# Seven-product steps of a matrix product keep their four weight differences in the ring of raw weights

### What is the reference?

```python
def conv_ffn(h, w_up, conv_w, conv_b, w_down):
    u = causal_dwconv(h @ w_up, conv_w, conv_b)
    gate, val = jnp.split(u, 2, axis=-1)
    return (jax.nn.gelu(gate) * val) @ w_down        # (256 x 5632) @ (5632 x 2048)

def reference(x, ...):
    for l in range(DEPTH):                           # DEPTH = 2
        x = x + mixer(rmsnorm(x, norm_mix[l]))
        x = x + conv_ffn(rmsnorm(x, norm_ffn[l]), ffn_w_up[l], ffn_conv_w[l], ffn_conv_b[l], ffn_w_down[l])
    return x
```

### What was edited?

The four differences are written over raw blocks in the two ring slots of the pair, after the high and low parts of the raw blocks have been made. `shared_made` now counts once for each fast step, and the loads that reuse the two slots wait for the split of the differences. Blocks 2 and 3 of `shared_hi` and `shared_lo` change places. `shared_w` is left as scratch for the additions at the end of a column block.

```diff
--- before.py
+++ after.py
@@ -466,6 +466,8 @@
                             put(ph.n_up + 2 * j + half - 1)
             if l:
                 for i, (j, half, p, _) in enumerate(DOWN_CHUNKS):
+                    if i >= RING and DOWN_CHUNKS[i - RING][3]:
+                        sp.wait_ge(shared_split, 2 * (DOWN_FAST.index((i - RING) // 2 * 2) + 1))
                     load(w_down[l], ph.q_down, i, slice((2 * j + half) * NB, (2 * j + half + 1) * NB), p)
                     if i in (0, 8):
                         fetch(ph.m_down - 2 + i // 8)
@@ -623,9 +625,9 @@
             act_f(w_hi[:, s, 1, :], raw[:, s, 1, :], ACT.Copy).then_inc(hi_ready, 1)
             if k:
                 eng.wait_ge(shared_used, k)
+            eng.wait_ge(shared_made, k + 1)
             for e in range(2):
-                eng.wait_ge(shared_made, 2 * k + e + 1)
-                act_f(shared_hi[:, 2 * e:2 * e + 2, :], shared_w[:, 2 * e:2 * e + 2, :], ACT.Copy).then_inc(shared_rounded, 1)
+                act_f(shared_hi[:, 2 * e:2 * e + 2, :], raw[:, s - 1:s + 1, e, :], ACT.Copy).then_inc(shared_rounded, 1)
 
         def copy_first(j):
 
@@ -1013,8 +1015,8 @@
             product(seven, fold(1), shared(1), first, last)
             product(five, x(1, 0), shared(0), first, last)
             pe.wait_ge(shared_split, 2 * k + 2)
-            product(six, fold(0), shared(2), first, last)
-            product(left + 1, x(1, 1), shared(3), False, False).then_inc(shared_used, 1)
+            product(six, fold(0), shared(3), first, last)
+            product(left + 1, x(1, 1), shared(2), False, False).then_inc(shared_used, 1)
 
         def chunk_values(q, c, bank, first, last):
 
@@ -1473,30 +1475,22 @@
             tt(fold_lo[:, :, lo:hi, :], sums[g][:, 0:3, :, :], fold_hi[:, :, lo:hi, :].bitcast(F32), ALU.subtract).then_inc(sums_lo, 1)
             tt(fold_first(1, g), sums[g][:, 3, :, :], fold_first(0, g).bitcast(F32), ALU.subtract).then_inc(sums_lo, 1)
 
-        def shared_sums(k, q, c):
-
-            s, turn = c % RING, q + c // RING
-            for u in range(2):
-                eng.wait_ge(landed[s + u], 16 * (turn + 1))
-            if k:
-                eng.wait_ge(shared_split, 2 * k)
-            if k == FAST:
-                eng.wait_ge(shared_added, 1)
-            tt(shared_w[:, 0:2, :], raw[:, s + 1, :, :], raw[:, s:s + 2, 0, :], ALU.subtract).then_inc(shared_made, 1)
-            eng.wait_ge(shared_made, 2 * k + 1)
-            step(tt(shared_w[:, 2, :], raw[:, s + 1, 1, :], shared_w[:, 0, :], ALU.subtract))
-            step.sync()
-            tt(shared_w[:, 3, :], raw[:, s, 1, :], shared_w[:, 2, :], ALU.subtract).then_inc(shared_made, 1)
-
         def shared_lows(k, q, c):
 
             s, turn = c % RING, q + c // RING
             eng.wait_ge(hi_ready, RING * turn + s + 1)
+            eng.wait_ge(lo_ready, RING * turn + s)
+            step(tt(raw[:, s - 1:s + 1, 0, :], raw[:, s, :, :], raw[:, s - 1:s + 1, 0, :], ALU.subtract))
             tt(w_lo[:, s, 1, :], raw[:, s, 1, :], w_hi[:, s, 1, :].bitcast(F32), ALU.subtract).then_inc(lo_ready, 1)
+            eng.wait_ge(lo_ready, RING * turn + s + 1)
+            step.sync()
+            step(tt(raw[:, s, 1, :], raw[:, s, 1, :], raw[:, s - 1, 0, :], ALU.subtract))
+            step.sync()
+            tt(raw[:, s - 1, 1, :], raw[:, s - 1, 1, :], raw[:, s, 1, :], ALU.subtract).then_inc(shared_made, 1)
             for e in range(2):
                 eng.wait_ge(shared_rounded, 2 * k + e + 1)
                 two = slice(2 * e, 2 * e + 2)
-                tt(shared_lo[:, two, :], shared_w[:, two, :], shared_hi[:, two, :].bitcast(F32), ALU.subtract).then_inc(shared_split, 1)
+                tt(shared_lo[:, two, :], raw[:, s - 1:s + 1, e, :], shared_hi[:, two, :].bitcast(F32), ALU.subtract).then_inc(shared_split, 1)
 
         def add_shared(j, part):
 
@@ -1951,8 +1945,6 @@
             step.base, step.n = 0, entered + (PAIRS - 1) * per_pair
             if l:
                 for i, (j, half, p, fast) in enumerate(DOWN_CHUNKS):
-                    if fast and half == 0:
-                        shared_sums(DOWN_FAST.index(i), ph.q_down, i)
                     if fast and half:
                         shared_lows(DOWN_FAST.index(i - 1), ph.q_down, i)
                     else:
```

### What does the profiler show before the change?

One profiled execution on the slowest core, in us unless ns is written; L12 is line 12 of the kernel. 1 busy time (PEld: TensorE's weight loads), 2 busy tenths in 40 slices (PEclk: granted clock), 3 DMA queues, 4 the chain that ended last, 5 costly groups with the idle time before them and its releaser, 6 DMA issues.

```text
span 2187.7 us, 28800 instructions
## 1 busy us (share of the span) xinstructions
PE 2181.4 (100%) x9944; PEld 1817.8 (83%) x9944; DVE 1522.8 (70%) x1965; ACT 1222.5 (56%) x1555; POOL 16.6 (1%) x48
## 2 busy tenths in 40 slices
PE   9999999999999999999999999999999999999999
PEld 8888888888888888888888888888888888888887
DVE  7877766777767676555566676566767676769875
ACT  6654445566666665444455465456666666655553
POOL 2000000000000000000000000000000000000000
PEclk9999999999999999999999999999999999999999
DMA  8766667777787777666676787577777878776674
GB/s 275 220 214 200 203 209 225 227 243 245 235 250 231 249 232 251 205 207 207 210 243 196 238 266 241 185 230 230 233 248 231 253 231 251 231 251 212 232 247 155
DMA packets 269346, 500.02 MB, mean 229 GB/s; under 512 B 18928, under 2 KB 56832, under 8 KB 269136
## 3 DMA queue, kind: packets, MB, share of 16 engines
q1 hardware_dynamic: 267408, 492.78, 71.4%
q0 software_dynamic: 1424, 5.60, 0.7%
q10 hardware_dynamic: 432, 0.56, 0.1%
HBM read 457.15 MB, written 41.71 MB: 228 GB/s over the span
## 4 chain that ended last, share of the span: by engine, by line
PE 98%; DVE 1%; DMA 0%; ACT 0%; issue 0%; DVEq 0%
PE ps L1029 21%; PE ps L1031 21%; PE ps L1030 21%; PE ps L974 8%; PE ps L975 8%; PE ps L976 8%; PE ps L951 5%; PE ps L955 3%; PE ps L986 1%; PE ps L987 1%; PE ps L985 1%; PE ps L1077 0%; PE ps L1124 0%; PE ps L1053 0%; DMA x_res<-x_t 0%; DVE w_lo L1282 0%
## 5 line engine op out<-in xcount | busy, mean ns | idle before, releaser
L1282 DVE TENSOR_TENSOR w_lo<-raw,w_hi 128x1024 fp32r<-128x1024 f32 x772 | 938.6, 1223 | 569.9 <-ACT w_hi L558 556.0
L558 ACT ACTIVATE w_hi<-raw 128x1024 fp32r<-128x1024 f32 x772 | 809.5, 1057 | 664.5 <-PE ps L1031 325.1
L1029 PE MATMUL ps<-w_hi,xs 128*128 128x512 f32 x2048 | 798.8, 390 | 0.3 <-DVE w_lo L1282 0.3
L1030 PE MATMUL ps<-w_lo,xs 128*128 128x512 f32 x2048 | 796.8, 389 | 0.0
L1031 PE MATMUL ps<-w_hi,xs 128*128 128x512 f32 x2048 | 796.8, 389 | 0.0
L1029 PEld LDWEIGHTS ps<-w_hi,xs 128*128 128x128 f32 x2048 | 384.5, 188 | 80.2 <-DVE w_lo L1282 1.0
L1031 PEld LDWEIGHTS ps<-w_hi,xs 128*128 128x128 f32 x2048 | 384.5, 188 | 80.0
L1030 PEld LDWEIGHTS ps<-w_lo,xs 128*128 128x128 f32 x2048 | 384.6, 188 | 79.3
L974 PE MATMUL ps<-w_hi,act 128*128 128x512 f32 x728 | 283.5, 389 | 0.1
L976 PE MATMUL ps<-w_hi,act 128*128 128x512 f32 x728 | 283.3, 389 | 0.0
L975 PE MATMUL ps<-w_lo,act 128*128 128x512 f32 x728 | 283.2, 389 | 0.0
(11 more groups left out here) (250 smaller groups left out, 1328.8 us busy)
## 6 DMA issues: line engine op xcount, KB each, us to landing
raw<-w_up SPq DMA_DIRECT2D x352, 512.0 KB, 4.4
raw<-w_in SPq DMA_DIRECT2D x191, 512.0 KB, 4.6
raw<-w_down SPq DMA_DIRECT2D x176, 512.0 KB, 4.6
turn_line<-cross SPq DMA_DIRECT2D x284, 128.0 KB, 2.5
h<-turn_line SPq DMA_DIRECT2D x71, 512.0 KB, 6.0
raw<-w_out SPq DMA_DIRECT2D x64, 512.0 KB, 4.7
prob_line<-probs_t SPq DMA_DIRECT2D x12, 192.0 KB, 3.5
probs<-prob_line SPq DMA_DIRECT2D x3, 768.0 KB, 6.2
```

What stands on the lines that cost most here:

```text
L558: act_f(w_hi[:, s, :, :], raw[:, s, :, :], ACT.Copy).then_inc(hi_ready, 1)
L1029: mm(out, x_hi, w_hi[:, s, u, :], start=first and u == 0, stop=False)
L1030: mm(out, x_hi, w_lo[:, s, u, :], start=False, stop=False)
L1282: tt(w_lo[:, s, :, :], raw[:, s, :, :], w_hi[:, s, :, :].bitcast(F32), ALU.subtract).then_inc(lo_ready, 1)
```

### How long did it take before?

| | |
|---|---|
| median of 3 runs | 2189.91 us (2189.83 to 2190.12) |
| profiled execution: its time, its span | 2189.59 us, 2187.7 us |
| TensorE matmul busy | 2181.4 us (100%) |
| VectorE busy | 1522.8 us (70%) |
| ScalarE busy | 1222.5 us (56%) |
| granted TensorE clock | 1.00 |
| DMA from HBM and to it | 229 GB/s mean |

### What was predicted before the run?

TensorE, never idle in this stage, was taken as the bound, its work unchanged; first-column-block delays of 2, 4.5 and 7 us by the third to fifth fast steps, about 7 us in sum, gave 2197 us, range 2192 to 2202.

### Did it help?

The kernel now needs 1.2% more time.

The changed kernel takes 2216.51 us (median of 4, 2214.88 to 2218.59) against 2189.87 us before: the ratio is 1.0122, 95% interval 1.0109 to 1.0136. That is 26.6 us slower. The direction was forecast, the size was not: 2197 us were predicted, at most 2202.

What follows compares the result with a forecast made beforehand.

Steps and rivals of the forecast that it cites:

- The other end that was considered: First column block: paired loads land in some 4 us, loop 11.4 us, last step 3.5 us late, 2193.4 us; "same" had 0.26.
- The start of the first fast step: First column block: landing about 1 us later, chain 0.6 us longer; second step's low parts at 2017.7, in time for 2018.3.
- The length of the loop: First column block: slot reload cycle of 12.6 us against 10.1 of TensorE; third to fifth steps 2, 4.5, 7 us late.
- The landing term: Within the first column block's slot reload cycle: landing of both loads of a fast pair, put at 5.25 us.
- The second column block: Two plain pairs lie between fast ones, 15.5 us of TensorE, so the slot reload cycle was claimed to fit there.

### Why was the prediction wrong in size?

**What was right.** The change leaves TensorE's work as it is and holds two slots of a four-slot ring longer; in the first column block, where every fast step reuses the slots of the fast step before, this closes a loop longer than TensorE's 10.2 us. With nothing but that hold added to the kernel before, in the first block alone, it took 7.6 us more (2197.55 against 2189.99 us), near the 7 us forecast for the whole change. That nearness is in part luck: the forecast was worked out for the new order of the work, this kernel has the old one, and with the new order the block lost 13.3 us. The other end that was considered, loads that land in 4 us once they are alone, did not come. The pair was not alone: VectorE makes the low parts of the plain pair right behind the split, and their reloads left behind the held ones, all four at 2035.6, 2036.1, 2036.8 and 2038.4 us; the pair landed 5.8 us behind its issue. The DMA queues stood idle before and were full behind (changed kernel; columns as in the earlier trace rows, DMA share next to last):

```profile
2034.00:2036.00 2.00, 1.48 (x6) 1.24 (x7) 2.00 (x3) 2.00 (x4) 0.00 (x0) 1.00 0.00 0
2038.00:2043.00 5.00, 5.00 (x23) 4.15 (x23) 2.02 (x3) 1.69 (x2) 0.00 (x0) 1.00 0.97 340
```

**The main cause of the outcome.** Reloads wait until the differences are split and no longer until the raw low parts are made. That hold alone, in both blocks and with the old order of the work, costs 14.9 us of the 26.6 (2204.88 us). With the new order and the differences in a buffer of their own, releasing the slots when the differences are made brings the kernel to 2196.36 us, and holding them until the split to 2216.70 us: 20.3 us for the hold between these two points. The new order counts too, but through the same loop: with the slots held until the split it adds 11.8 us (2216.70 against 2204.88 us), since the differences now come later; with the early release at most 6.4 us are left. The new order with no held slot at all was not run. Writing in place shows no cost of its own: 2216.70 us without it, 2216.51 with it. SyncE's queue says the same in the changed kernel (waits from 2000 to 2172 us; the first line is new against before):

```profile
SPq L373 <- DVE shared_lo L1493: 69.8, 10, 7.9
SPq L373 <- DVE w_lo L1284: 43.5, 30, 6.4
```

Three steps of the prediction failed.

**The start of the first fast step.** The prediction gave the chain of differences only 0.6 us more and the landing 1 us, and let the split of the second fast step come in time, at 2017.7 against 2018.3 us (its own terms, 2015.9 + 1 + 0.6, make 2017.5). TensorE could start that step's first shared product only at 2020.73 us, 2.4 late. The old differences need only the loads; the new ones also wait for the half rounding of the second chunk, and this waits for TensorE to free a `w_hi` slot. Before (timeline, first fast step):

```profile
1999.19 1.23 DVE L1485 TENSOR_TENSOR shared_w<-raw 128x1024 f32<-128x1024 f32 x1 [0.66 <-DMA raw<-w_down]
...
2001.02 0.63 ACT L623 ACTIVATE w_hi<-raw 128x512 fp32r<-128x512 f32 x1 [1.66 <-PE ps L976]
...
2003.53 2.35 DVE L1499 TENSOR_TENSOR shared_lo<-shared_w,shared_hi 128x1024 fp32r<-128x1024 f32 x2
```

After:

```profile
2000.92 0.63 ACT L625 ACTIVATE w_hi<-raw 128x512 fp32r<-128x512 f32 x1 [1.66 <-PE ps L978]
2001.58 1.23 DVE L1483 TENSOR_TENSOR raw<-raw 128x1024 f32<-128x1024 f32 x1 [1.07 <-ACT w_hi L625]
...
2005.99 2.36 DVE L1493 TENSOR_TENSOR shared_lo<-raw,shared_hi 128x1024 fp32r<-128x1024 f32 x2 [1.12 <-ACT shared_hi L630]
```

The first difference starts 2.4 us later, the split ends 2.5 us later (2008.35 instead of 2005.88), and so do the first held reloads. Lead that the prediction counted on was gone before the loop began.

**The length of the loop.** The loop from one reload of the slots to the next (landing, half rounding, differences and low half, rounding, two low parts) was put at 12.6 us and measured 13.8: the first shared products of the second to fifth fast step start at 2020.73, 2034.52, 2048.30 and 2062.06 us. The landing term was 5.25 and is 6.26 (2035.63 to 2041.89, issue included); it was taken from one pair of the old kernel, and now loads leave in bunches, as the four above. The rest, 0.2 us, are mostly hand-overs of 0.02 to 0.1 us between engines, left out in a sum of durations. Together, 2.4 us at the second step and 3.6 us at each of the three after it (13.8 against 10.2 of TensorE), these two errors account for 13.1 us; block 1 lost 13.3.

**The second column block.** "The loop fits there" was right of the slots of the fast pair and wrong of the block, which lost 12.1 us. SyncE issues in program order, so a load that waits for a held slot also stops everything behind it: the two transfers that turn a block of the residual, for which ScalarE then waits ahead of its next roundings, and behind these transfers loads whose slots are free (one left at 2137.51 us, with the low part of its slot ready at 2133.28). The Trainium skill ("DMA: Bandwidth & Descriptors", section "Anatomy of one DMA — SWDGE (gpsimd) path") has the ground for it, in a section on transfers that GpSimd issues: a semaphore wait takes place on the issuing sequencer, not in the DMA engines. The traces agree for SyncE, whose queue waited the 69.8 us above for splits. The changed kernel, at the worst place (chain that ended last):

```profile
2131.04 0.37 SPq L373
2131.45 0.47 SPq L393
...
2132.92 4.18 DMA turn_line<-cross
2137.12 5.08 DMA h<-turn_line
...
2142.76 0.61 ACT x_res L611
2143.38 0.96 ACT w_hi L560
```

The held load leaves at 2131.04, and the round trip behind it ends in ScalarE's rounding of the next chunk at 2143.38. The fast step that follows waits 2.90 us for its differences. The same chain has the turn before: a held load at 2111.74, the fetch of the turned block behind it at 2112.18, and on through ScalarE and VectorE to the held load at 2131.04, 19.3 us where TensorE needs 15.6 for its 69 matmuls. So the second block has a longer loop of its own, and it goes through the transfers. From the seventh to the eighth fast step and from the ninth to the tenth it took TensorE 20.3 and 21.1 us in place of 15.6, 10.1 of the 12.1 us. Issuing these transfers ahead of the held loads gave block 2 back 5.1 us and took 7.5 us in block 1 (2217.27 us in all); copying the turned block two chunks later gave back 1.1 us (2215.00 us in all, within the spread), since a load behind the same transfers was as late. So the mechanism, a held load in an in-order queue, is seen in the traces, while no single one of the things behind it owns the 12.1 us. What block 2 would lose with no transfers in this queue at all was not tried.

**The clock.** A small part is TensorE's clock, which the prediction left out. It is at 0.91 from 2020 to 2060 us and at 0.96 from 2100 to 2140 and from 2140 to 2180 us, where it was 1.00 before. Behind the 2.90 us wait that ends at 2151.43 the matmuls first follow each other by 0.23 us and then by 0.43 us, the 2.4 and 1.2 GHz levels:

```profile
2151.43 0.50 PE L987 MATMUL ps<-shared_hi,fold_hi 128*128 128x512 f32 x1 [2.90 <-DVE shared_lo L1493]
...
2152.01 0.40 PE L989 MATMUL ps<-shared_hi,fold_lo 128*128 128x512 f32 x1
2152.24 0.40 PE L987 MATMUL ps<-shared_hi,act 128*128 128x512 f32 x1
...
2154.28 0.63 PE L987 MATMUL ps<-shared_hi,act 128*128 128x512 f32 x1
2154.70 0.63 PE L988 MATMUL ps<-shared_lo,act 128*128 128x512 f32 x1
```

The 12 matmuls took 4.1 us in place of 2.7, and the next two 0.3 us more than at full rate. No wait follows, so about 1.7 us of the 25 are the clock there. The two other slow stretches add next to nothing, by an estimate from the rows. The one in block 1 (2048.30 to 2053.95) lies ahead of a fast step that still waits 0.70 us for its split, and the one from 2122.14 to 2125.55 ahead of a split whose first half only ends at 2129.88, and is taken up by TensorE at 2130.10.

### What carries over to other kernels?

When a slot of a ring is put to a second use, write down the new cycle: release, issue, landing, every engine's turn up to the next release. Compare it with the period of the bottleneck engine between two uses of the same slot, and measure the terms from start to start, so that hand-overs are in them. Then look at what stands behind the delayed load in the issuing engine's program order, since it waits too, whatever it needs. An engine shown at 99% does not tell whether there is lead to spend; the time between the arrival of an operand and its use does.

### What did the runs show of the hardware that was not expected?

Less data moved, and each load took longer. From 2020 to 2060 us the mean DMA share fell from 0.76 to 0.56, while the median time from issue to landing of one 512 KB load rose from 4.7 to 5.8 us (2000 to 2060 us). The mean hides two states: an idle queue while the slots are held, share 0.00 from 2034 to 2036 us, and a full one when four loads have left within 2.8 us, share 0.97 and 340 GB/s from 2038 to 2043 us. No run here shows how fast a pair would land alone.

And a TensorE that has waited 2.90 us can come back at full rate and fall to half of it 1.3 us later, as shown above; so a part of the price of a wait can appear in the matmuls behind it. It need not: behind the waits of 2.23 and 2.48 us that end at 2020.73 and 2034.52 the matmuls follow each other by 0.23 us from the second on, and behind another 2.90 us wait, at 2048.30, they are slow at once.
